# First norm's statistics ahead of the modulation, convolution tiles back through DRAM, phase order made by stepped reads

### What is the reference?

```python
# four layers with mixers LRU, convolution, attention, LRU; D = 1024
def _modulate(x, shift, scale):
    return _rmsnorm(x) * (1 + scale) + shift

def _conformer_conv(h, w_pw1, b_pw1, dw_w, dw_b, ln_g, ln_b, w_pw2, b_pw2):
    val, gate = jnp.split(h @ w_pw1 + b_pw1, 2, axis=-1)
    z = val * jax.nn.sigmoid(gate)
    z = _dwconv_centred(z, dw_w, dw_b)          # 31 taps
    z = jax.nn.silu(_layernorm(z, ln_g, ln_b))
    return z @ w_pw2 + b_pw2

# per layer, [sh1, sc1, g1, sh2, sc2, g2] = silu(cond) @ w_mod + b_mod:
h = _modulate(x, sh1, sc1)
x = x + g1 * mixer(h)
h = _modulate(x, sh2, sc2)
x = x + g2 * _sq_relu_mlp(h, w_ff1, w_ff2)
```

### What does the change do?

1. Start: TensorE takes the statistics of the first norm ahead of the w_mod tiles. ScalarE does all squares and roots first, VectorE multiplies x by the root in place (norm_tmp), and all shifts come behind. The first mixer needs xT as scratch, and x is read again from the input for the residual, in both kernels.
2. h is always written in token order. The gating reads PSUM and the sigmoid with a step of 4 elements instead, and the residual behind the second pointwise product reads PSUM with a step and x in order.
3. A group's Silu goes to a DRAM scratch in one DMA from SyncE, and one DMA from GpSimd's queue reads it back with channels on partitions.
4. TensorE takes the first block's second pointwise product chunk by chunk (k outermost), in all 8 PSUM banks, as chunks arrive.
5. The layer norm's subtraction and product act on two groups in one instruction.

```diff
@@ -220,6 +220,7 @@
     v_out = dout('v_out', [T, D])
     y_out = dout('y_out', [D, T])
     o_scr = nc.dram_tensor('o_scr', [NCH, 128, T], BF16, kind="Internal").ap()
+    zs_scr = nc.dram_tensor('zs_scr', [32, 128, 512], BF16, kind="Internal").ap()
     x_scr = nc.dram_tensor('x_scr', [128, NCH, T], F32, kind="Internal").ap()
 
     es = ExitStack()
@@ -270,7 +271,8 @@
         s_cini, s_gb2, s_xb2, s_t1, s_zs = sem('cini'), sem('gb2'), sem('xb2'), sem('t1'), sem('zs')
         s_pw2, s_cres, s_ldt = sem('pw2'), sem('cres'), sem('ld_dwt')
         s_zf = [sem('z_phase%d' % i) for i in range(2)]
-        s_zb = [sem('z_back%d' % i) for i in range(4)]
+        s_zd = [sem('z_out%d' % i) for i in range(4)]
+        s_zb = [sem('z_back%d' % i) for i in range(8)]
         s_ninit, s_qkv, s_qev, s_kvf, s_kvb = sem('ninit'), sem('qkv'), sem('qev'), sem('kvf'), sem('kvb')
         s_S, s_add, s_exp, s_pv = sem('S'), sem('add'), sem('exp'), sem('pv')
         s_den, s_R, s_on, s_no, s_nres = sem('den'), sem('R'), sem('on'), sem('no'), sem('nres')
@@ -391,6 +393,16 @@
                 return hflat[:, 1024 * g:1024 * g + 1024].bitcast(F32)
             return scr[:, 8192 + 512 * (g - 16):8704 + 512 * (g - 16)]
 
+        def yf_pair(g):
+
+            if g < 16:
+                return hflat[:, 1024 * g:1024 * g + 2048].bitcast(F32).rearrange("p (g n) -> p g n", g=2)
+            return scr[:, 8192 + 512 * (g - 16):9216 + 512 * (g - 16)].rearrange("p (g n) -> p g n", g=2)
+
+        def pw2_bank(v):
+
+            return v if v < 8 else v % 4
+
 
         QT = scr[:, 0:2560].bitcast(BF16).rearrange("p (b h n) -> p b h n", b=5, h=2)
         KT = [scr[:, 2560 + 1024 * i:3584 + 1024 * i].bitcast(BF16) for i in range(2)]
@@ -409,13 +421,9 @@
 
         KV = [(0, 0), (0, 1), (0, 2), (1, 0), (1, 1), (1, 2), (0, 3), (1, 3)]
 
-        def h_out(r, tb, c):
-
-            dst = h[:, c, tb * TB:(tb + 1) * TB]
-            return dst.rearrange("p (s q u) -> p s u q", s=2, q=4) if r == 2 else dst
-
-        def h_in(r, tmp):
-            return tmp.rearrange("p (s u q) -> p s u q", s=2, q=4) if r == 2 else tmp
+        def norm_tmp(r, tb, c):
+
+            return xs(c, tb) if r == 0 else tmps[((r * NTB + tb) * NCH + c) % 3]
 
         def sq_dst(r, tb, c):
             if r == 5:
@@ -607,19 +615,28 @@
                         pe.matmul(ps[:, 4, :], bones, ybf[n % 2], start=(n == 0), stop=(n == 31))
                         pe.matmul(ps[:, 5, :], bones, ysq[n % 2], start=(n == 0), stop=(n == 31)).then_inc(s_cst, 1)
                 w2 = [wtile(('pw2', 0, i))[:, 0:4096].rearrange("p (k n) -> p k n", k=8) for i in range(2)]
-                for i in range(4):
-                    w.wait_ge(s_zb[i], 64 * 8)
-                for tb in range(NTB):
+
+                w.wait_ge(s_cln, 3)
+                for k in range(NCH):
+                    w.wait_ge(s_zb[k], 64)
+                    for oc in range(NCH):
+                        w.wait_ge(*tile_ready(TILE_AT['pw2', 0, oc // 4]))
+                        mm = pe.matmul(ps[:, oc, :], w2[oc // 4][:, k, (oc % 4) * 128:(oc % 4 + 1) * 128],
+                                       zsT[k][:, :, 0:128], start=(k == 0), stop=(k == NCH - 1))
+                        if k == NCH - 1:
+                            mm.then_inc(s_pw2, 1)
+                for tb in range(1, NTB):
                     for oc in range(NCH):
                         v = tb * NCH + oc
-                        w.wait_ge(*tile_ready(TILE_AT['pw2', 0, oc // 4]))
-                        if v >= 4:
-                            w.wait_ge(s_cres, 2 * (v - 3))
+                        w.wait_ge(s_cres, 2 * (v - 3 if v >= 12 else v - 7))
                         for k in range(NCH):
                             mm = pe.matmul(ps[:, v % 4, :], w2[oc // 4][:, k, (oc % 4) * 128:(oc % 4 + 1) * 128],
-                                           zsT[k][:, :, tb * 128:(tb + 1) * 128], start=(k == 0), stop=(k == NCH - 1))
+                                           zsT[k][:, :, tb * 128:(tb + 1) * 128],
+                                           start=(k == 0), stop=(k == NCH - 1))
                         mm.then_inc(s_pw2, 1)
-                        if tb and oc == 3:
+                        if oc == 3:
+
+                            w.wait_ge(s_cres, 2 * 7)
                             stats(r, tb - 1)
                 stats(r, NTB - 1)
 
@@ -765,10 +782,10 @@
 
             w.wait_ge(s_scb, 1)
             w.wait_ge(s_ones, 1)
+            for tb in range(NTB):
+                stats(0, tb)
             for cg in range(4):
                 mod_tile(0, cg, 7)
-            for tb in range(NTB):
-                stats(0, tb)
             for l in range(LAYERS):
                 if l % 3 == 0:
                     lru(l, l // 3)
@@ -824,7 +841,7 @@
                 l, a = r // 2, 24 * (r % 2)
                 w.wait_ge(s_mod, mod_base(l) + (2 if r == 0 else 8 if l == 0 else 4))
                 w.wait_ge(s_tmp, i + 1)
-                act.activation(out=h_out(r, tb, c), in_=h_in(r, tmps[i % 3]), func=AF.Identity,
+                act.activation(out=h[:, c, tb * TB:(tb + 1) * TB], in_=norm_tmp(r, tb, c), func=AF.Identity,
                                bias=mod[:, l, a + c:a + c + 1],
                                scale=mod[:, l, a + 8 + c:a + 9 + c]).then_inc(s_ha, 1)
 
@@ -884,6 +901,7 @@
 
 
                 w.wait_ge(s_tmp, (2 * l * NTB + 4) * NCH)
+                w.wait_ge(s_hv, (2 * l * NTB + 4) * 4)
                 if j:
                     w.wait_ge(s_stx, 64)
                 tap(0)
@@ -930,9 +948,9 @@
                 act.activation(out=crstd, in_=crstd, func=AF.Exp, scale=-0.5).then_inc(s_csq, 1)
                 table('silu_and_others')
                 for g in range(32):
-                    w.wait_ge(s_t1, 2 * g + 2)
+                    w.wait_ge(s_t1, 2 * (g // 2) + 2)
                     if g >= 4:
-                        w.wait_ge(s_zb[g % 4], 64 * (g // 4))
+                        w.wait_ge(s_zd[g % 4], 16 * (g // 4))
                     act.activation(out=zst[g % 4], in_=yf(g), func=AF.Silu, bias=sm[:, olb + g:olb + g + 1],
                                    scale=sm[:, olg + g:olg + g + 1]).then_inc(s_zs, 1)
                 tail(2 * l + 1, True)
@@ -1028,7 +1046,10 @@
             for tb in range(NTB):
                 for c in range(NCH):
                     square(0, tb, c)
-                root(0, tb)
+                    if tb and c == 5:
+                        root(0, tb - 1)
+            root(0, NTB - 1)
+            for tb in range(NTB):
                 for c in range(0, NCH, 2):
                     shift(0, tb, c)
             for l in range(LAYERS):
@@ -1059,20 +1080,26 @@
                 i = (r * NTB + tb) * NCH + c
                 w.wait_ge(s_rstd, r * NTB + tb + 1)
 
-                if i >= 3:
+                if r == 0:
+                    w.wait_ge(s_sq, i + 1)
+                elif i >= 35:
                     n = i - 3
                     if n % 2 == 0:
                         w.wait_ge(s_ha, n // 2 + 1)
                     else:
                         w.wait_ge(s_hv, n // 2 + 1)
-                dve.tensor_tensor(out=tmps[i % 3], in0=xs(c, tb), in1=rstd[tb % 2], op=ALU.mult).then_inc(s_tmp, 1)
-                if c % 2:
-                    l, a = r // 2, 24 * (r % 2)
-                    w.wait_ge(s_mod, mod_base(l) + (2 if r == 0 else 8 if l == 0 else 4))
-                    w.wait_ge(s_tmp, i + 1)
-                    dve.tensor_scalar(out=h_out(r, tb, c), in0=h_in(r, tmps[i % 3]),
-                                      scalar1=mod[:, l, a + 8 + c:a + 9 + c], scalar2=mod[:, l, a + c:a + c + 1],
-                                      op0=ALU.mult, op1=ALU.add).then_inc(s_hv, 1)
+                dve.tensor_tensor(out=norm_tmp(r, tb, c), in0=xs(c, tb), in1=rstd[tb % 2], op=ALU.mult).then_inc(s_tmp, 1)
+                if c % 2 and r:
+                    shift(r, tb, c)
+
+            def shift(r, tb, c):
+                i = (r * NTB + tb) * NCH + c
+                l, a = r // 2, 24 * (r % 2)
+                w.wait_ge(s_mod, mod_base(l) + (2 if r == 0 else 8 if l == 0 else 4))
+                w.wait_ge(s_tmp, i + 1)
+                dve.tensor_scalar(out=h[:, c, tb * TB:(tb + 1) * TB], in0=norm_tmp(r, tb, c),
+                                  scalar1=mod[:, l, a + 8 + c:a + 9 + c], scalar2=mod[:, l, a + c:a + c + 1],
+                                  op0=ALU.mult, op1=ALU.add).then_inc(s_hv, 1)
 
             def final(tb, c):
                 n = tb * NCH + c
@@ -1238,9 +1265,9 @@
                         for s2 in range(2):
                             dve.scalar_tensor_tensor(
                                 out=zv[:, :, 2 * tb + s2, 4:68],
-                                in0=ps[:, (2 * i) % 8, 256 * s2:256 * s2 + 256].rearrange("p (q u) -> p q u", q=4),
+                                in0=ps[:, (2 * i) % 8, 256 * s2:256 * s2 + 256].rearrange("p (u q) -> p q u", q=4),
```

(36 more changed lines are left out.)

### What did one profiled run look like?

One profiled execution on the slowest core, in us unless ns is written; L12 is line 12 of the kernel. 1 busy time (PEld: TensorE's weight loads), 2 busy tenths in 40 slices (PEclk: granted clock), 3 DMA queues, 4 the chain that ended last, 5 costly groups with the idle time before them and its releaser, 6 DMA issues.

```text
span 3756.2 us, 46163 instructions; the slowest of 8 cores (3724.1 to 3756.2 us)
## 1 busy us (share of the span) xinstructions
PE 3176.2 (85%) x16384; PEld 1461.8 (39%) x16384; DVE 2001.8 (53%) x2592; ACT 1572.5 (42%) x1925; POOL 175.9 (5%) x217
## 2 busy tenths in 40 slices
PE   1675799999897389999888887899999666899998
PEld 0232244444343134444444444344444222344443
DVE  1877654444737463344644444644346897644445
ACT  2678641122725340221456666522114799522113
POOL 1000000000000000000100000000001000000000
PEclk9887789999998688999999999999999887899999
DMA  9052545433240144642553425074436120422122
GB/s 195 12 70 32 123 68 79 68 57 45 35 88 12 36 68 57 82 57 31 57 86 65 82 61 113 13 112 56 68 46 112 23 34 12 116 43 43 25 46 90
DMA packets 231599, 236.40 MB, mean 63 GB/s; under 512 B 38608, under 2 KB 190800, under 8 KB 230864
## 3 DMA queue, kind: packets, MB, share of 16 engines
q0 software_dynamic: 173392, 157.30, 30.6%
q1 hardware_dynamic: 57984, 76.15, 6.7%
HBM read 344.43 MB, written 37.36 MB: 102 GB/s over the span
## 4 chain that ended last, share of the span: by engine, by line
PE 74%; ACT 9%; DVE 7%; issue 4%; DMA 3%; SPq 2%; POOL 0%; another core or an unknown queue 0%; DVEq 0%; ACTq 0%; POOLq 0%
PE ps L746 24%; PE ps L759 23%; PE ps L484 3%; PE ps L586 3%; PE ps L561 3%; PE ps L465 3%; PE ps L677 2%; PE ps L648 2%; PE ps L505 2%; SPq L1617 2%; PE ps L692 2%; DVE ps L1326 2%; PE ps L600 2%; PE ps L725 1%; DVE scr L1068 1%
## 5 line engine op out<-in xcount | busy, mean ns | idle before, releaser
L746 PE MATMUL ps<-h,wr 128*128 128x512 bf16 x4096 | 914.8, 386 | 28.4 <-ACT scr L1015 28.3
L759 PE MATMUL ps<-scr,wr 128*128 128x512 bf16 x4096 | 901.0, 383 | 1.9 <-DVE xT L1423 1.9
L1015 ACT ACTIVATE scr<-ps 128x512 f32<-128x512 f32 x512 | 304.9, 597 | 1290.7 <-PE ps L746 1285.6
L1415 DVE TENSOR_TENSOR scr<-scr 128x512 bf16<-128x512 f32 x512 | 353.7, 692 | 566.5 <-ACT scr L1015 566.5
L1423 DVE SCALAR_TENSOR_TENSOR xT<-ps,mod,xT 128x512 f32<-128x512 f32 x512 | 385.9, 754 | 462.3 <-PE ps L759 462.2
L746 PEld LDWEIGHTS ps<-h,wr 128*128 128x128 bf16 x4096 | 403.3, 99 | 524.2 <-issue 89.3
L759 PEld LDWEIGHTS ps<-scr,wr 128*128 128x128 bf16 x4096 | 402.6, 98 | 492.9 <-issue 42.4
L484 PE MATMUL ps<-scr,wr 128*128 128x512 bf16 x512 | 170.0, 488 | 166.7 <-ACT xT L851 120.7
L806 ACT ACTIVATE h<-xT 128x512 bf16<-128x512 f32 x256 | 160.1, 636 | 270.1 <-DVE xT L1423 118.2
L977 ACT ACTIVATE scr<-ps 128x1024 bf16<-128x1024 f32 (+1 forms) x160 | 153.9, 982 | 167.6 <-DVE ps L1326 124.5
L1326 DVE TENSOR_TENSOR ps<-ps,scr 128x1024 f32<-128x1024 f32 (+3 forms) x128 | 111.8, 896 | 167.1 <-PE ps L677 166.9
(11 more groups left out here) (126 smaller groups left out, 3003.0 us busy)
## 6 DMA issues: line engine op xcount, KB each, us to landing
wr<-w_ff POOLq DMA_DIRECT2D x64, 1024.0 KB, 14.2
scr<-w_mod POOLq DMA_DIRECT2D x48, 1024.0 KB, 21.5
xT<-xin SPq DMA_DIRECT2D x4, 2048.0 KB, 35.3
wr<-lru_w_in POOLq DMA_DIRECT2D x16, 512.0 KB, 23.7
k_out<-scr SPq DMA_DIRECT2D x32, 256.0 KB, 5.1
v_out<-scr SPq DMA_DIRECT2D x32, 256.0 KB, 2.3
x_scr<-xT SPq DMA_DIRECT2D x4, 2048.0 KB, 11.7
y_out<-scr SPq DMA_DIRECT2D x32, 256.0 KB, 2.1
```

Source lines behind the costliest of these rows:

```text
L746: mm = pe.matmul(ps[:, (v - 1) % 3, :], w1[c // 4][:, k, (c % 4) * 128:(c % 4 + 1) * 128], h[:, k, tb * TB:(tb + 1) * TB], start=(k == 0), ...
L759: mm = pe.matmul(ps[:, 3 + (v - 1) % 3, :], w2[k // 4][:, k % 4, oc * 128:(oc + 1) * 128], hid[:, k, tb * TB:(tb + 1) * TB], start=(k == 0 ...
L1015: act.activation(out=rl[(v - 1) % 3], in_=ps[:, (v - 1) % 3, :], func=AF.Relu).then_inc(s_relu, 1)
L1415: dve.tensor_tensor(out=hid[:, c, tb * TB:(tb + 1) * TB], in0=q, in1=q, op=ALU.mult).then_inc(s_hid, 1)
```

### What were the times without the change?

| | us |
|---|---|
| median of 3 executions (lowest, highest) | 3760.05 (3744.94, 3867.41) |
| profiled execution, its time | 3757.77 |
| its span on the slowest core (core 4) | 3756.2 |
| spans of all cores | 3724.1 to 3756.2 |
| PE busy | 3176.2 (85%) |
| DVE busy | 2001.8 (53%) |
| ACT busy | 1572.5 (42%) |
| share of SPq L1617 in the chain that ended last | 2% |

### What was predicted before the run?

The prediction took TensorE to bound most of the span, with waits in three places: 36 + 10 + 45 = 91 us less, minus about 4 for waits that reappear, giving 3673 us (3640 to 3712, 8 chances in 10).

### What happened to the run time?

Run time went down by 2.8%.

The changed kernel takes 3665.23 us (median of 4 executions), the kernel before 3759.64 us (median of 4 beside it). The ratio is 0.9719, with a 95% interval of 0.9663 to 0.9775: faster by 2.8%, which is 106 us of 3760. Some executions had one die at a lower granted clock; the ratios leave them out, and the raw medians do not. The profiled execution took 3654.15 us, with a span of 3652.6 us on core 2.

What follows compares the result with a forecast made beforehand.

Steps and rivals of the forecast that it cites:

- The start: Start of the kernel: statistics ready near 62 us, first layer's products begin near 68 instead of 105.68, 36 us less.
- the three places of the forecast: Where TensorE waits for something else: start (36 us), norm behind the first MLP (10 us), convolution (45 us).
- only 16 shifts of ScalarE stand behind the tiles: At the start: after the modulation tiles only 16 ScalarE shifts of 0.82 us remain, beside VectorE's.
- The norm behind the first MLP: Shifts writing h in order cost ScalarE 0.80 us, not 2.86; TensorE waits 9.7 us there; 10 us taken as gain.
- The gating, which now reads its operands with a step: Gating ahead of the convolution: stepped reads cost nothing, as VectorE has 65 us of waiting there.
- The way back and the residual: Convolution: first block's products done near 1250 us, not 1300; residual 0.6 us; stage ends near 1311, not 1356: 45 less.
- Then VectorE sets the pace: Convolution, behind the first block: VectorE's residuals, product and half shift, 24 times, bound the stage; 2.33 us each before.
- The rival, that stepped reads of PSUM cost 5.6 ns an element: Convolution: residual takes 1.4 us, all 45 us given back; with a late input too, near 3765 us; no chance of its own.
- The products chunk by chunk: Convolution's second pointwise product: first block done near 1250 us, soon after transfers end near 1247; no separate gain given.
- The waits that reappear: Whole kernel, place not named: about 4 us taken off the summed gain of 91.

### Why was the prediction right, and where its terms were off?

The main cause of the outcome: in the convolution the 128 direct DMAs of the way back were issued in one queue's row of 0.59 us each, 76 us in all, while TensorE waited 88.8 us. With one DMA a group in each direction, on two queues, the stage from the first depthwise product to the last residual fell from 234.9 to 179.2 us. With the direct way put back in the changed kernel it was 219.0 us; with the same 128 direct DMAs spread over two queues it was 179.0. About 40 of the 56 us are thus the row of issues. The start gave 31 us more, and the writes of h in token order 17.

The forecast was 3673 us (3640 to 3712), 87 us less than before, and the kernel took 3665.23, at a ratio of 0.9719, which is 106 us less. The gains came in the three places of the forecast and by the means that it named. But at the start it left out VectorE, in the convolution it named the wrong engine as the one that sets the pace, and that the total came close is partly luck: errors of 5 to 11 us in its terms have both signs.

- The start: forecast 36 us less, products beginning near 68 us. They began at 74.6 and the gain was 31. The step that failed is "only 16 shifts of ScalarE stand behind the tiles". VectorE's products in place stood there too: from 61.12 to 70.8 us it was multiplying (16 products), and it added the modulation's bias at 70.76, though TensorE had the tiles done at 66.96. That is 3.8 of the 6.6 us. The rest lies ahead of it: the statistics ended at 63.8 us, not near 62, and the tiles' products, 3.35 us, came behind them. The landing of the input was read well (55 forecast, 56.3 measured). With the start changed alone in the old kernel, the first product began at 74.3 to 76.7 us and the first mixer took no longer (402 to 413 us against 412 to 421), so nothing was given back there.
- The norm behind the first MLP: forecast 10 us, from TensorE's wait of 9.7. The first pointwise stage indeed became 10.3 us shorter, but the MLP ahead of it 6.5 as well. The step was mis-sized because it took one row of waits for the whole cost. TensorE's waits for the squares and for the residuals of that MLP, 4.0 and 1.9 us on core 4, fell to 0.3 and 0: ScalarE's shifts of 2.86 us each had held them up too. And the 10.3 are not the wait alone, which only fell to 2.6 us: on core 4 TensorE was also busy 110.9 us instead of 114.4 in that stage, at a granted clock of 1.00 instead of 0.95. With the stepped writes put back both stages grew again, by 10.4 and 6.5 us, and the three waits returned (9.7, 4.0 and 1.9 us on core 4).
- The gating, which now reads its operands with a step: forecast to cost nothing. It went from 0.478 to 0.666 us a piece, 64 pieces, and the stage became shorter all the same.
- The way back and the residual: forecast 45 us, measured 56. The end of the first block was timed well: near 1250 us, less the 52 us gained ahead of it, against 1202.9 measured. What was forecast behind it, 61 us to the end of the stage (1311), took 48. The forecast's own terms do not give the 61: 24 outputs of two residuals of 0.6, a product of 0.69 and half a shift of 0.55 are 52 us, an end at 1302 and 54 us less; 61 would be 28 outputs. Mis-sized was also the residual, taken as 0.6 us: it measured 0.476, so an output costs VectorE 2 x 0.476 + 0.69 + 0.27 = 1.91 us. The step that failed is "Then VectorE sets the pace": TensorE needs 8 matmuls in 1.73 us and 8 of statistics in every 8 outputs, 1.94 us an output, and was busy from 1202.7 to 1250.9 us without a gap.
- The rival, that stepped reads of PSUM cost 5.6 ns an element, fell: 256 elements with an inner step of 512 bytes took 0.476 us, as long as the gating took with no step at all (0.478). With PSUM in order and x read and written in SBUF with a step of 16 bytes, the residual took 0.670 us. The gating, which reads both PSUM and the sigmoid in SBUF with a step of 16 bytes, took 0.666; which of its two reads costs the 0.19 us is not shown, so a step of 16 bytes in PSUM was never measured by itself. The forecast gave 3765 us for this rival together with a start that gains nothing. That does not come out of its terms: with nothing from the start and the convolution they leave 3760 - 10 + 4 = 3754. The Trainium skill, "SBUF — State Buffer", section "Door 1: The DMA port swizzle", says that SBUF has 16-byte cachelines and that an access which crosses to a new line pays a penalty; the traces agree for x, with a step of 16 bytes in SBUF (0.670 against 0.476 us).
- The products chunk by chunk were in the forecast only as the early end of the first block. Taken output by output they made the stage 14 us longer. The parts undone one at a time (40 us for the way back, 14 for this order, 8 for the residual) add up to more than 56: they overlap, and the pairs of groups were not tried alone.
- The waits that reappear were put at 4 us. In the profiled execution the last mixer and the last MLP together took 12 us more than before in the median, all on cores 0 to 3 (398 to 406 us in the mixer against 379 to 385 before, 480 to 482 in the MLP against 471 to 472 on the same cores), at a granted clock of 0.76 to 0.81 in the mixer (0.83 to 0.85 before) and 0.96 in the MLP (0.98). With the products taken output by output, with the direct way on one queue and with the phase order undone, the last mixer took 378 to 389 us again; with the direct way on two queues 386 to 402. With the start alone changed, two cores lost time in the same two stages (391 and 393 us, then 482). In the kernel before, two cores had lost 26 us in the second MLP (501.5 against 475 us, at 0.93 against 0.98). Such losses come and go between executions of one kernel: cores 2 and 3 of the changed kernel took 3653 and 3649 us in the profiled execution and 3625 and 3617 in another. So no part of the change is shown to cause them; whether one makes them more frequent was not tested, and stays open.

The Trainium skill, "DMA: Bandwidth & Descriptors", section "Issuing engines are not separate DMA queues", says that starting DMAs on several engines saves only the time it takes to initiate them, which it calls usually small beside the DMA. Here it was not small: a transfer of 32 KB landed in 1.9 us, but 128 issues took 80 us on one queue, and the second queue made the stage 40 us shorter than with one. The measurement decides.

### What carries over to other kernels?

Where many small DMAs stand between two stages, multiply the issue time of one by their number and set it beside the engine that feeds them: here 128 x 0.59 us against VectorE's 38 us. Cut the number on one queue, by a layout that one DMA can turn or by a second queue, until the producer sets the pace: here both ways brought the stage to the same 179 us. Where a permutation must be made somewhere, try it as a long step in VectorE's reads of PSUM, with SBUF in order; and when work is moved ahead of a late arrival, look also for the engine whose queue still stands between the arrival and the first use.

### What had not been expected of the hardware

- VectorE's read of PSUM with an inner step of 512 bytes was free (0.476 us for 256 elements), while a step of 16 bytes in the SBUF operand that it reads and writes cost 0.19 us (0.670), and ScalarE's write with a step of 128 bytes cost 2 us for 512 elements (2.86 against 0.80).
- One DMA between SBUF and DRAM of 128 KB was issued in 0.32 us by SyncE where one of 32 KB within SBUF took 0.59; GpSimd took 0.55 for the way back from DRAM and 0.50 for the direct one, but 0.88 for a 1 MB tile of the MLP's weights.
